# Hybrid decoder step: index scores three at a time and earlier, one feature tile moved into the attention loop with eviction ahead of the cast, probabilities divided on ScalarE

### What does this kernel compute?

```python
u = rms_norm(x, p['g_pre_mix'])
(q, k, v, qi, ki, wi, bx, gb, gc, glu, zg, xbc, dt) = jnp.split(u @ p['w_in'], cuts, axis=-1)
...
s = jnp.einsum('bqhd,bsd->bqhs', qi, ki) * IDX_DIM ** -0.5            # 8 index heads of 32
score = jnp.einsum('bqhs,bqh->bqs', jax.nn.relu(s), wi * N_IDX_HEADS ** -0.5)
_, idx = lax.top_k(where(causal, score, -inf), topk)                  # 128 keys of the prompt
...
logits = jnp.where(chosen, q @ k, -jnp.inf)                           # 4 heads of 64
y_a = jax.nn.softmax(logits * HEAD_DIM ** -0.5) @ v
```

### What was edited?

- The subtractions that make the lower parts of slabs 1 and 2 move from GpSimd to VectorE, and their casts on ScalarE stand ahead of all token tiles instead of between the evictions.
- The sample rows of slab 0 come after the first tile of slab 1. The index queries and keys are turned inside that sample tile, and the 24 index products come in eight places, three at a time after every second k, instead of six places of four.
- The small sum for `dt` moves behind the index scores on VectorE, and the rotary step of the keys and samples from top-k round 4 to round 8.
- `SPREAD_FROM` 7 becomes 6: one feature tile less before the samples' rows, one more in the loop (240 products in it become 288), spread anew over the steps.
- In the loop ScalarE evicts a finished feature tile before it casts the weights of the tile after next, and the first part's tile also before the step's exponential.
- VectorE only takes the reciprocal of the sum; ScalarE multiplies the probabilities by it.

```diff
-        SPREAD_FROM = 7
+        SPREAD_FROM = 6
-        STEP_PRODUCTS = (14, 12, 13, 9, 13, 9, 13, 9, 13, 9, 9)
+        STEP_PRODUCTS = [(16, 16), (16, 12)] + [(12, 12)] * 7 + [(12, 16), (16, 16)]
...
-        IDX_PLACES = [(1, 1, 1), (1, 2, 0), (1, 2, 1), (1, 3, 0), (1, 3, 1), (1, 4, 0)]
-        IDX_AT = {place: range(4 * i, 4 * i + 4) for i, place in enumerate(IDX_PLACES)}
+        TOK_TILES = [(0, t) for t in range(QT)] + [(1, 0), (0, QT)] + [(1, t) for t in range(1, QT + 1)] +             [(2, t) for t in range(QT + 1)]
+        TURN_QI = (0, QT, 0)
+        IDX_PLACES = [(0, QT, 3)] + [(1, 1, q) for q in range(4)] + [(1, 2, q) for q in range(3)]
+        IDX_AT = {place: range(3 * i, 3 * i + 3) for i, place in enumerate(IDX_PLACES)}
...
+                            if k % 2:
+                                if (s, t, k // 2) == TURN_QI:
+                                    pe.wait_ge(*past(layer, rope_done, 2))
+                                    pe.wait_ge(*past(layer, tok_ready, QT))
+                                    turn(tok_qi, 0, bank(4))
+                                    turn(tok_qi, 1, bank(5))
+                                    turn(ki_four, 0, bank(6))
+                                idx_products((s, t, k // 2))
...
-                    slab_upper(1, 0)
+                    for s in range(1, N_TOK):
+                        for i in range(len(tok_pieces[s])):
+                            slab_upper(s, i)
...
+                        for i in tiles_ending(j, 0):
+                            tile_out(i)
+                            feat_i[0] += 1
+                        if 1 <= j <= len(STEPS):
+                            i = j - 1
+                            keys = (STEPS[i][0] + 1) * P
+                            act.wait_ge(*past(layer, denom_turned, i + 2))
+                            act.activation(rect[:, i % 2, 0:keys], rect[:, i % 2, 0:keys], ACT.Copy, scale=rden[:, i % 2:i % 2 + 1])\
+                               .then_inc(prob_ready, 1)
                         if j < len(STEPS):
...
                         for i in tiles_ending(j, 0):
-                            feature_out(i + 1)
+                            tile_upper(i + 2)
...
                         for i in tiles_ending(j, 1):
-                            feature_out(i + 1)
+                            tile_out(i)
+                            feat_i[0] += 1
+                            tile_upper(i + 2)
...
+                    for s in range(1, N_TOK):
+                        for i in range(len(tok_pieces[s])):
+                            slab_lower(s, i)
                     dve.memset(tap_col[96:P], 0.0).then_inc(tap_cols_ready, 1)
...
-                        if r == 4:
+                        if r == 8:
                             rope_tiles(tok_k, HEADS, HD, 16, tab, 2 * (QT + 1) + QT).then_inc(rope_done, 1)
...
-                            step(dve.reciprocal(rden[:, b2], denom[:, b2]))
-                            settle()
-                            dve.tensor_scalar(rect[:, i % 2, 0:keys], rect[:, i % 2, 0:keys], rden[:, b2], None, ALU.mult)\
-                               .then_inc(prob_ready, 1)
+                            dve.reciprocal(rden[:, b2], denom[:, b2]).then_inc(denom_turned, 1)
...
-                    for s in range(1, N_TOK):
-                        for i in range(len(tok_pieces[s])):
-                            slab_lower(s, i)
                     tile_lower(0)
```

More of the change, by code:

```diff
@@ L363, in hybrid_decoder @@
         x_kept, x_back = sem("x_kept", 32), sem("x_back", 32)
-        first_lo = x8_turned
-        per_layer[first_lo.num] = 2
-        slab_hi, slab_lo = sem("slab_hi", 5), sem("slab_lo", 3)
+        slab_hi, slab_lo = sem("slab_hi", 5), sem("slab_lo", 5)
         tile_in = [sem(f"tile_in{i}", 64 if i < 2 else 80) for i in range(4)]
@@ L386, in hybrid_decoder @@
                                                        sem("mixed_out", 4))
+        denom_turned = x8_turned
+        per_layer[denom_turned.num] = 16
         vec, conv_c_done = sem("vec"), sem("conv_c_done", 2)
@@ L447, in hybrid_decoder @@
         TAIL_TILES = 2
-        STEP_PRODUCTS = (14, 12, 13, 9, 13, 9, 13, 9, 13, 9, 9)
+        STEP_PRODUCTS = [(16, 16), (16, 12)] + [(12, 12)] * 7 + [(12, 16), (16, 16)]
         LOOP_TILES = SPREAD_FROM + NS * PER_SPREAD // PER_TILE
-        DENSE_STEPS = 11
         TAIL_PRODUCTS = (8, 20, 20, 12, 36)
@@ L473, in hybrid_decoder, with step_products @@
         IDX = [(blk, h) for blk in range(1, QT) for h in range(IH)]
-        IDX_PLACES = [(1, 1, 1), (1, 2, 0), (1, 2, 1), (1, 3, 0), (1, 3, 1), (1, 4, 0)]
-        IDX_AT = {place: range(4 * i, 4 * i + 4) for i, place in enumerate(IDX_PLACES)}
+        TOK_TILES = [(0, t) for t in range(QT)] + [(1, 0), (0, QT)] + [(1, t) for t in range(1, QT + 1)] +             [(2, t) for t in range(QT + 1)]
+        TURN_QI = (0, QT, 0)
+        IDX_PLACES = [(0, QT, 3)] + [(1, 1, q) for q in range(4)] + [(1, 2, q) for q in range(3)]
+        IDX_AT = {place: range(3 * i, 3 * i + 3) for i, place in enumerate(IDX_PLACES)}
         def tok_bank(g):
-            return 2 + g % 2 if g > QT else 7 if g == QT else 2 + g
+            return 2 + g % 2 if g >= QT else 2 + g
         def tile_bank(i):
             return 2 * (i % 2) if i <= LOOP_TILES else 0
-        def step_products(j):
-            return STEP_PRODUCTS[j] if 0 <= j < DENSE_STEPS else 0
+        def step_products(j, part):
+            return STEP_PRODUCTS[j][part] if 0 <= j < len(STEP_PRODUCTS) else 0
         def tiles_ending(j, part):
-            first = LOOP_TILES * PER_TILE + sum(2 * step_products(i) for i in range(j)) + part * step_products(j)
-            last = first + step_products(j)
+            first = LOOP_TILES * PER_TILE + sum(sum(STEP_PRODUCTS[i]) for i in range(min(j, len(STEP_PRODUCTS)))) + part * step_products(j, 0)
+            last = first + step_products(j, part)
             return [i for i in range(LOOP_TILES, LAST_TILE) if first < (i + 1) * PER_TILE <= last]
@@ L708, in turn @@
                         last.then_inc(turn_done, 1)
-                    g = 0
-                    for s in range(N_TOK):
-                        if s == 1:
+                    starts = [a for a, _, _, _ in tok_pieces[0]]
+                    for k in range(KC):
+                        pe.wait_ge(*past(layer, m_lo_ready, k + 1))
+                        if k in starts:
+                            pe.wait_ge(*past(layer, slab_lo, starts.index(k) + 1))
+                        hi, lo = tok_k_of(tw_hi, 0, k), tok_k_of(tw_lo, 0, k)
+                        for t in range(QT):
+                            to = bank(tok_bank(t))[:, 0:tok_w[0]]
+                            u_k, lo_k = u_hi[:, k, t * P:(t + 1) * P], m_lo[k][:, t * P:(t + 1) * P]
+                            pe.matmul(to, u_k, hi, start=(k == 0), stop=False)
+                            pe.matmul(to, u_k, lo, start=False, stop=False)
+                            last = pe.matmul(to, lo_k, hi, start=False, stop=(k == KC - 1))
+                            if k == KC - 1:
+                                last.then_inc(tok_summed, 1)
+                    for g, (s, t) in list(enumerate(TOK_TILES))[QT:]:
+                        if (s, t) == (1, 0):
                             pe.wait_ge(*past(layer, root_ready, 1))
@@ L728, in _ @@
                               .then_inc(states_turned, 1)
[L729 to L770, removed]
@@ new lines, in _ @@
+                        m = P if t < QT else NS
+                        to = bank(tok_bank(g))[0:m, 0:tok_w[s]]
+                        pe.wait_ge(*past(layer, tok_ready, g - 1 if g > QT + 1 else g - QT + 1))
+                        for k in range(KC):
+                            if t == 0 and k in [a for a, _, _, _ in tok_pieces[s]]:
+                                pe.wait_ge(*past(layer, slab_lo, sum(len(p) for p in tok_pieces[:s]) +
+                                           [a for a, _, _, _ in tok_pieces[s]].index(k) + 1))
+                            u_k, lo_k = u_hi[:, k, t * P:t * P + m], m_lo[k][:, t * P:t * P + m]
+                            hi, lo = tok_k_of(tw_hi, s, k), tok_k_of(tw_lo, s, k)
+                            pe.matmul(to, u_k, hi, start=(k == 0), stop=False)
+                            pe.matmul(to, u_k, lo, start=False, stop=False)
+                            last = pe.matmul(to, lo_k, hi, start=False, stop=(k == KC - 1))
+                            if k == KC - 1:
+                                last.then_inc(tok_summed, 1)
+                            if k % 2:
[6 more added lines that the diff above has]
+                                idx_products((s, t, k // 2))
@@ L779, in feature_products @@
                                 if i >= 2:
-                                    pe.wait_ge(*past(layer, feat_ready, i - 1 if i <= LOOP_TILES + 1 else i))
```

(77 more changed lines are left out.)

### What does the profiler show before the change?

The page is one execution under the profiler, slowest core; times in us unless marked ns, Lnnn a source line. Parts: engine busy times, 40 slices in busy tenths (PEclk is TensorE's granted clock), DMA queues, the critical chain, the costliest instruction groups (busy, mean ns, idle before and its releaser), DMA issues.

```text
span 1463.3 us, 29326 instructions
## 1 busy us (share of the span) xinstructions
PE 1368.9 (94%) x11014; PEld 1267.0 (87%) x11014; DVE 1017.8 (70%) x2141; ACT 652.4 (45%) x1202; POOL 184.2 (13%) x132
## 2 busy tenths in 40 slices
PE   5999979997999999999879998899979999999997
PEld 5789865787999999999767997648979999999996
DVE  5489898744899999322366898987259999982223
ACT  4443335444556666322244422445344665653222
POOL 0334312021000000001030442121100000000000
PEclk9999989998999999999979999999989999999998
DMA  7443231221523333433254333212223233335321
GB/s 267 123 126 101 66 94 61 93 72 44 159 73 108 107 101 101 155 91 98 95 165 127 100 84 94 66 69 82 88 81 108 88 114 102 100 97 160 88 88 59
DMA packets 223892, 149.85 MB, mean 102 GB/s; under 512 B 13650, under 2 KB 218810, under 8 KB 222758
## 3 DMA queue, kind: packets, MB, share of 16 engines
q1 hardware_dynamic: 221174, 141.09, 32.4%
q0 software_dynamic: 2624, 7.48, 1.4%
HBM read 128.92 MB, written 16.03 MB: 99 GB/s over the span
## 4 chain that ended last, share of the span: by engine, by line
PE 80%; DVE 14%; ACT 3%; issue 2%; SPq 1%; DMA 0%; POOL 0%; DVEq 0%; ACTq 0%
PE PS L684 29%; PE PS L1149 24%; PE PS L785 11%; PE PS L756 2%; PE PS L757 2%; PE PS L758 2%; PE PS L912 1%; DVE side L2016 1%; DVE x L2281 1%; PE PS L663 1%; PE PS L700 1%; PE PS L739 1%; PE PS L740 1%; PE PS L741 1%; DVE arena L1768 1%
## 5 line engine op out<-in xcount | busy, mean ns | idle before, releaser
L1149 PE MATMUL PS<-b_hi,a_hi 128*128 128x260 f32 x1008 | 286.2, 284 | 3.0 <-DVE last_lo L2364 2.2
L1149 PE MATMUL PS<-b_lo,a_hi 128*128 128x260 f32 x1008 | 284.4, 282 | 0.0
L2169 DVE TENSOR_TENSOR w_lo<-ring,w_hi 128x640 fp32r<-128x640 f32 (+2 forms) x88 | 87.5, 995 | 242.4 <-ACT w_hi L1403 242.1
L1149 PEld LDWEIGHTS PS<-b_hi,a_hi 128*128 128x128 f32 x1008 | 189.9, 188 | 4.5 <-DVE last_lo L2364 2.7
L1149 PEld LDWEIGHTS PS<-b_lo,a_hi 128*128 128x128 f32 x1008 | 190.3, 189 | 0.0
L1403 ACT CAST w_hi<-ring 128x1024 fp32r<-128x1024 f32 (+2 forms) x92 | 80.1, 871 | 234.3 <-PE PS L684 234.3
L785 PE MATMUL PS<-u_hi,w_hi 128*128 128x260 f32 x576 | 123.4, 296 | 13.6 <-ACT hid L1345 13.6
L684 PE MATMUL PS<-hid_hi,w_lo 128*128 128x260 f32 x656 | 132.3, 283 | 0.0
L684 PE MATMUL PS<-hid_hi,w_hi 128*128 128x260 f32 x656 | 132.1, 283 | 0.0
L684 PE MATMUL PS<-hid_lo,w_hi 128*128 128x260 f32 x656 | 131.9, 283 | 0.0
L1149 PE MATMUL PS<-b_hi,s_lo 128*128 128x260 f32 x432 | 122.1, 283 | 0.0
(11 more groups left out here) (401 smaller groups left out, 3329.1 us busy)
## 6 DMA issues: line engine op xcount, KB each, us to landing
ring<-in_ffn_gate SPq DMA_DIRECT2D x44, 512.0 KB, 3.7
ring<-in_ffn_up SPq DMA_DIRECT2D x44, 512.0 KB, 3.7
ring<-in_w_in SPq DMA_DIRECT2D x36, 512.0 KB, 3.6
ring<-in_ffn_down SPq DMA_DIRECT2D x32, 384.0 KB, 3.4
ring<-in_ffn_down SPq DMA_DIRECT2D x32, 320.0 KB, 3.0
x_store<-x SPq DMA_DIRECT2D x4, 2080.0 KB
x<-x_store SPq DMA_DIRECT2D x4, 2080.0 KB, 8.3
ring<-in_w_out SPq DMA_DIRECT2D x16, 512.0 KB, 4.2
```

The costliest lines, as they stand in the source:

```text
L1149: ins = pe.matmul(bank(ACC[up][to])[:, 0:HALF], w[:, k, :], b[:, k, :], start=(start and k == 0 and w is whi and b is bhi), stop=(k == KC ...
L2169: dve.tensor_tensor(w_lo[part % 2][:, 0:n, :], raw[part % 4][:, 0:n, :], w_hi[part % 2][:, 0:n, :].bitcast(F32), ALU.subtract).then_inc(pa ...
```

### How fast was the old version?

| | before |
|---|---|
| median of 3 runs, us (lowest to highest) | 1467.91 (1467.59 to 1468.53) |
| profiled execution, us / its span | 1465.05 / 1463.3 |
| PE, PEld busy, share of the span | 94%, 87% |
| DVE, ACT, POOL busy, share of the span | 70%, 45%, 13% |
| chain that ended last: PE, DVE, ACT | 80%, 14%, 3% |
| mean granted TensorE clock, share of full speed | 0.964 |

### What did the forecast say?

TensorE was taken to bound the stage before the attention loop, VectorE the loop. Per layer -5.8 (tile), -6 (loop) and +4 us (index scores) gave -7.8, so -15.6 us in two layers: 1452 us, range 1438 to 1466.

### Did it help?

About level: a run takes 0.34% less time than it did.

| | before | after |
|---|---|---|
| median, us (lowest to highest), 20 runs each | 1467.11 (1465.27 to 1469.38) | 1463.22 (1457.20 to 1466.89) |
| ratio after to before, 95% interval | | 0.9966 (0.9956 to 0.9977) |
| profiled execution, us / its span | 1465.05 / 1463.3 | 1466.37 / 1464.6 |
| mean granted TensorE clock, profiled execution | 0.964 | 0.962 |
| chain that ended last: PE, DVE, ACT | 80%, 14%, 3% | 79%, 15%, 2% |

The change makes the kernel 3.9 us faster; 15.6 were forecast. The profiled execution of after is one of the slower of its runs, of which 8 of 20 took 1457 to 1460 us at a mean granted clock of 0.968 to 0.970 and 7 took 1466 to 1467 us at 0.962, while those of before stay between 1465 and 1470 us at clocks from 0.962 to 0.973.

What follows compares the result with a forecast made beforehand.

Steps and rivals of the forecast that it cites:

- The feature tile leaves the stage ahead of the loop: Stage before the attention loop, bounded by TensorE: moving one tile into the loop's empty time saves 5.8 us a layer.
- TensorE waits 4 us a layer for the additions of the index scores: Index scores: products come in some 11 us, VectorE's additions need longer, 12.99 us for 21, so +4 us a layer.
- VectorE reaches the end of its top-k earlier and does not hold up the samples' rows: Sample stage: VectorE gets to its top-k several us earlier and should not delay the stage; no separate term in the sum.
- The loop gets 6 us a layer shorter, with the tile in it: Attention loop: overlapping gains from division and evictions, less ScalarE's added work and one more TensorE tile, count -6 us a layer.
- The division on ScalarE: Attention loop: VectorE loses 16 instructions of 9.22 us, mostly where it sets the pace; part of the -6 us a layer.
- The eviction ahead of the cast: Attention loop: evicting a tile before the next weight cast attacks TensorE's 6.4 us of eviction waits; part of -6 us a layer.

### Why the forecast had the right sign and four times the size

It was said that the time falls by 15.6 us, from 1467.9 to 1452 us, by 7.8 us in each layer. It fell from 1467.1 to 1463.2 us, by 3.9 us in all, inside the range that was given. The main cause of the small gain lies in the attention loop: it was to get 6 us a layer shorter with one more tile in it, and got 3.5 us longer in the profiled execution (101.6 instead of 98.1 us in the first layer). Up to step 12 it got 2.2 us shorter, and its end got 5.7 us longer, which takes back the 5.3 us that the stage ahead of the loop gave. TensorE comes to step 12 earlier with no feature product left, stands still for 3.77 us until VectorE has worked through its other tasks, and then goes at the lower of its two clock levels (1.2 instead of 2.4 GHz) for 13.7 us (in the profiled execution), through the part of the loop that TensorE bounds. With 28 unread matmuls put into that wait, and nothing else altered, the kernel took 1459.2 us instead of 1463.2.

So the clock accounts for 4.0 of the 11.7 us that were missing. With the wait filled the loop still took 97.5 and 99.0 us, against 98.1 and 98.0 before the change: up to step 12 it was 3.5 and 1.9 us shorter, behind it 2.9 us longer. That the sign came out right is in part luck: the cost of the index scores that was forecast did not come either, and the two misses worked against each other.

The wait of 3.77 us is the rest of a chain through three engines: from the end of TensorE's products for the samples' states in step 11 over VectorE's tasks and the division to TensorE's transposes of step 12 it took 7.9 us in the first layer, and 7.2 us before the change. VectorE itself had stood still for 3.48 us until those products came, which it did not before; so work taken off VectorE ahead of step 11 could not shorten this wait. That is read from the order of the instructions; no run altered the chain alone.

- **The feature tile leaves the stage ahead of the loop: -5.8 us a layer.** Right: from the last token product to the last spreading of a sample's rows it took 63.94 us instead of 69.26. With the tile alone put back the stretch was 69.7 us.
- **TensorE waits 4 us a layer for the additions of the index scores.** This step missed: the stage grew by 1.4 and 1.0 us. The products were put at 1.4 us from one group of three to the next; in the trace they come every 1.9 to 2.3 us, since three index products themselves take 0.71 to 1.14 us. At that pace VectorE's additions keep up: before their weight loads the index products waited for ScalarE's rectifying 2.0 us in both layers together, against 0.5 us before the change. The stage of the token products took 73.0 instead of 71.6 us in the profiled execution, and 71.6 to 72.9 us in other runs of the same stage.
- **VectorE reaches the end of its top-k earlier and does not hold up the samples' rows.** Right: the last maximum ends 8.8 us earlier, at 130.2 instead of 139.0 us, and the spreading of the rows 3.3 us earlier, at 136.2 us.
- **The loop gets 6 us a layer shorter, with the tile in it.** This is the step that failed: it got 3.5 us longer, and with the wait filled it was 0.6 us shorter in the first layer and 1.0 us longer in the second. The gain was added up from a stretch in which VectorE set the pace, 170 to 240 us, and taken for the whole loop. Up to the mask of step 12 it was there: 67.7 and 66.9 us with the tile put back ahead of the loop, 73.1 us before the change. The tile then takes 3.2 to 3.9 us of it again: once VectorE is relieved TensorE is the busier of the two, from 200 to 226 us for 24.67 us of 26 against VectorE's 20.22. Its size stays open, since the clock differs between these traces: with the wait filled in both, the same difference was -0.4 and 4.0 us. Behind step 12 nothing was to be gained: this stretch before the change, busy times of TensorE, its weight loads, VectorE, ScalarE, GpSimd, and the clock:

```profile
240.00:266.00 26.00, 25.32 (x211) 10.81 (x211) 21.57 (x88) 14.21 (x30) 4.38 (x7) 1.00 0.02 6
```

  TensorE was busy for 25.3 us of 26 at the full clock. After the change the same work, from the mask of step 12 to the last mixing of values, took 30.7 us instead of 24.95.
- **What made the end of the loop longer.** With the wait filled it took 27.9 us: 2.8 us were the clock's, which was at half level there for 3.4 us instead of 13.3. With the division put back on VectorE as well it took 25.3 us, another 2.6 us less. In the first layer TensorE's waits for the division were 1.78 us in this stretch with it on ScalarE, where it stands behind a table load and 3.23 us of activations, and 0.22 us with it on VectorE. Behind the longest of these waits the clock fell again for 3.4 us, so the 24 matmuls of a convolution took longer (the wait filled, first with the division on ScalarE, then on VectorE):

```profile
246.23 4.36 PE L906 MATMUL PS<-arena,side 128*32 128x492 f32 x24
```

```profile
246.64 2.66 PE L906 MATMUL PS<-arena,side 128*32 128x492 f32 x24
```

  The remaining 0.4 us were not looked into. VectorE, done with less, only waits longer; this is its wait for the samples' states spread by TensorE in the loop of the first layer, before and after:

```profile
DVE side L2075 <- PE PS L887: 2.8, 3, 1.2
```

```profile
DVE side L2083 <- PE PS L881: 10.1, 4, 4.5
```

- **The division on ScalarE.** Counted as a gain of VectorE's 9.2 us where it sets the pace. With the wait filled, the kernel took 1459.2 us with the division on ScalarE and 1457.4 us with it on VectorE: what it gives up to step 12 (3.1 and 1.5 us a layer) it takes behind it (2.6 and 2.3 us). As a change of its own it is worth nothing that these runs can tell.
- **The eviction ahead of the cast.** The 6.4 us in which feature products waited for evictions are gone from the list of waits, as was said. It was not tried alone; with the tile put back the new loop was 0.7 and 1.8 us shorter in all than the old one (97.4 and 96.2 us against 98.1 and 98.0), at 20.5 and 17.1 us of half level.

Before the change the clock was at half level for as long within the loop, 17.1 us, but in stretches where VectorE set the pace: in the first layer 10.2 us between 187.8 and 198.0 us and 6.8 us between 232.1 and 238.9 us, and none behind the mask of step 12 at 239.5 us. VectorE was busy for 27.70 us of 30 from 170 to 200 us and for 13.23 us of 14 from 226 to 240 us. The second time fell on TensorE's work ahead of the transposes of step 12, which then had only 0.94 us left to wait. The Trainium skill describes the same chain in TensorE: Matmul & The Clock Gate, section "HAM oscillation — how this bites in real kernels": a wait of TensorE within a loop lets its clock drop, so that what follows it starts at the lower rate; there the wait is for a DMA, here for VectorE and ScalarE. This trace agrees: after the wait of 3.77 us the clock was 0.50 from 234 to 247 us, and 0.98 there with the wait filled.

### What carries over to other kernels?

Work moved into an engine's empty time is worth what the next engine in the chain leaves of it: add up the gain stretch by stretch to the end of the stage, and ask of each stretch who bounds it once the first engine is relieved. Where independent products fill waits, look for the longest wait that has none left: here it was at step 12, behind the last of them at step 10, and the clock that fell in it cost 2.8 us at the end of the loop. A division that is moved to an engine with idle time stands there behind whatever that engine's program has ahead of it.

### What did the runs show of the hardware?

28 matmuls a layer that nobody reads, 3.61 us of work, made the kernel 4.0 us faster: from 234 to 247 us the granted clock was 0.98 of full speed with them and 0.50 without.

VectorE's first rotary product of the index queries took 4.29 us before the change, while GpSimd subtracted the slabs, and 0.43 us after it, when GpSimd was idle (4.27 and 0.43 us in the second layer); here are both, as instructions in order of time:

```profile
44.86 4.29 DVE L1768 TENSOR_TENSOR arena<-arena,cst 128x256 f32<-128x256 f32 x1 [11.55 <-ACT arena L1307]
```

```profile
43.20 0.43 DVE L1774 TENSOR_TENSOR arena<-arena,cst 128x256 f32<-128x256 f32 x1 [1.06 <-ACT arena L1305]
```

The three subtractions themselves took 13.8 us on GpSimd and 6.7 us on VectorE. The Trainium skill has it in GPSIMD Engine Reference, section "1. Specifications", that GpSimd shares its interfaces to SBUF with VectorE and contends with VectorE's instructions of two SBUF inputs. The product has two such inputs, and the trace agrees.
